# One SBUF region for the weights of all stages, weights loaded and split one stage early, y split in layer C, last projection in one sweep

## The chip, the cores and the metric

The kernel runs on one core of a Trainium2 chip. The metric is device time in microseconds (us) of one execution. Engines are named as in the profile: PE is TensorE, PEld its weight loads, DVE VectorE, ACT ScalarE, POOL GpSimd, SP the engine that issues nearly all DMAs (SPq is its queue of issues).

## What is computed

One step of a two-layer hybrid encoder for a prompt of 2048 rows and a sample of 32 rows, width 1024, in float32. Layer 0 is gated linear attention (GLA) beside sliding-window attention (SWA) with one output projection; layer 1 ("layer C") is a Mamba-2 scan. Cut to what the change touches:

```
# end of layer 0
x1 = x + o @ w_out_ab
# layer 1, per group g of 4 (8 heads of 64, state 128)
h = rms_norm(x1, rms_g[1])
z, xbc, dt = split(h @ w_in_c)            # z: gate, xbc: x, B, C channels
xbc = silu(causal_conv(xbc))
y = ssd_scan(x, B, C, softplus(dt), A) + d_skip * x
y = rms_norm(y * silu(z)) * g_y           # g_y: 2048 factors, one for each row of w_out_c
y_out = x1 + y @ w_out_c                  # 2048 x 1024
```

Every large product is made of three float32r products: each operand is split into a high part (a rounded copy) and a low part (the rest), and high*high + high*low + low*high is summed in PSUM.

## The kernel before

The rows are worked on in NT = 17 tiles: tile 0 is the sample (32 rows), tiles 1 to 16 are prompt tiles of 128 rows. The program is a row of stages with a barrier between them: `setup`, `layer_gla`, `layer_swa`, `layer_c`, `project_c`. In each, every engine has its own instruction stream written out in order; semaphores tie the streams together. `x.t` is the tile, `done(eng, sem, x)` waits until unit x has raised a semaphore.

**End of layer_swa.** For the last tile PE turns the attention output and ends the output projection (L1468); ACT makes the high part of it (L1061), DVE the low part (`ob_low`, L1250); DVE adds the residual in two halves (`residual`, L1258); then follow norm, transposes, the splits of h1, the time step, and the stores. SP reads the last tile's x at L917.

**layer_c** goes over 4 groups x 17 tiles = 68 units. For each group weights of 128x8x768 (`wx`, x/B/C channels) and 128x8x512 (`wz`, gate) come in raw, ACT makes the high part (L1878, L1884) and DVE the low part (L2056, L2061). Group 0's are loaded (L1700, L1704) and split at the start of the stage, in front of the tiles of h (L1708) and the first state (L1736, turned on PE at L2120); those of group g+1 are split in the steps of tiles 14 and 15. In one step of `cur` (with `nxt` and `prv` its neighbours) PE's order is: gate product of `nxt` (24 matmuls, L2137; it waits for `zs_made` of `cur`, since both use one PSUM bank), two of three channel slots (48, L2146), transposes of `prv`'s y (L2176), transposes of x (L2202), B and C products, the third slot, 16 in-chunk products (L2216), the state product (L2223). DVE's order is: sums of `prv`, decays (L1954, from `acb` and `dtk`, loaded by SP after `prv`'s y is stored), convolution taps, activation, then `turned`, which takes `prv`'s y out of PSUM times g_y (L2012), then `scan`: L2025 xdt, L2027, L2028, L2031 xw, L2035 (`m_made`), L2037 xd, L2042, L2044, L2047, L2018 (`zs_made` of `nxt`), L2051 (state). SP stores each y piece (L1727).

**project_c** makes two sweeps over the tiles, one for each half of w_out_c's columns (512). The first half `wc` comes in during layer C, the second is loaded at the stage's start (L2316). ACT and DVE split the weights of a half at the sweep's start (L2339, L2367: 16 pieces each) and, in each sweep, each tile's y (L2331, L2361); PE does 48 matmuls for each tile and half (L2398). The code of this stage and all that the diff touches is below.

## Time and profile before

| | |
|---|---|
| median of 3 runs | 3050.02 us (3048.14 to 3057.54) |
| the profiled execution's own time | 3055.4 us |
| span of its trace | 3053.5 us |
| PE busy | 2790.2 us (91%) |
| DVE busy | 1766.8 us (58%) |
| ACT busy | 1308.5 us (43%) |

The span is the stretch from the first to the last record of the trace; all times of rows below are counted from its start. The end of a matmul is modelled, so PE reads busy through waits shorter than a matmul; the start of the next weight load (PEld) and of the next matmul tell them.

### The profile page before, as it was taken

The page shows a single profiled execution, that of the slowest core. Times are in us where ns is not written, and L with a number is a line of the kernel's source. Part 1 is how long each engine was busy: PE and PEld are TensorE (multiplying, and loading weights), DVE is VectorE, ACT ScalarE, POOL GpSimd, SP SyncE. Part 2 cuts the span into 40 slices and gives each one's busy share as a digit, 9 for nine tenths or more (in the row PEclk, how much of TensorE's full clock was granted, in tenths as well). Part 3 has the DMA queues.
Part 4 walks back from the last instruction along what each step waited for, and adds up shares of the span by engine and source line. Part 5 has one row for each costly group of instructions (what it writes and reads, how often), then busy time and mean ns, then how long its engine had stood idle before and what let it go on. Part 6 is the DMA issues. An engine that isn't in the chain of part 4 may idle for free. (4 is left out here: it accounts for less than half of the span.)

```text
span 3053.5 us, 44872 instructions
## 1 busy us (share of the span) xinstructions
PE 2790.2 (91%) x16154; PEld 2321.7 (76%) x16154; DVE 1766.8 (58%) x4144; ACT 1308.5 (43%) x2635; POOL 45.0 (1%) x165
## 2 busy tenths in 40 slices
PE   6999997888888988499998999999998999699999
PEld 3798886566767766378886888778886888578787
DVE  3344444534444444368888788878887888632322
ACT  3455554433444334234454444544454445321211
POOL 0000000000000000000000000000000000000000
PEclk9999998999999999699998999999998999899999
DMA  5222222322222222533334333433334332154343
GB/s 190 79 88 86 88 88 85 111 78 95 87 101 100 95 81 84 170 102 97 97 101 127 102 97 97 118 115 98 98 105 152 96 96 83 42 204 144 121 145 112
DMA packets 281129, 324.89 MB, mean 106 GB/s; under 512 B 52808, under 2 KB 208971, under 8 KB 276779
## 3 DMA queue, kind: packets, MB, share of 16 engines
q1 hardware_dynamic: 279010, 317.77, 32.7%
q10 hardware_dynamic: 1992, 5.48, 0.5%
q8 instruction: 75, 1.23, 0.2%
q14 instruction: 52, 0.42, 0.0%
HBM read 238.89 MB, written 84.30 MB: 106 GB/s over the span
## 5 line engine op out<-in xcount | busy, mean ns | idle before, releaser
L2146 PE MATMUL bank<-h_high,wx_high 128*128 128x256 f32 (+1 forms) x1536 | 463.5, 302 | 2.4 <-DVE wx_low L2056 2.2
L2146 PE MATMUL bank<-h_high,wx_low 128*128 128x256 f32 (+1 forms) x1536 | 438.3, 285 | 0.0
L2146 PE MATMUL bank<-h_low,wx_high 128*128 128x256 f32 (+1 forms) x1536 | 437.6, 285 | 0.0
L2146 PEld LDWEIGHTS bank<-h_high,wx_high 128*128 128x128 f32 x1536 | 293.9, 191 | 24.7 <-issue 17.1
L2146 PEld LDWEIGHTS bank<-h_high,wx_low 128*128 128x128 f32 x1536 | 293.7, 191 | 17.4 <-issue 14.9
L2146 PEld LDWEIGHTS bank<-h_low,wx_high 128*128 128x128 f32 x1536 | 292.8, 191 | 0.0
L1967 DVE SCALAR_TENSOR_TENSOR conv_acc<-u,convw,conv_acc 128x256 f32<-128x256 f32 (+1 forms) x576 | 247.2, 484 | 13.4 <-ACT conv_acc L1849 11.1
L2137 PE MATMUL bank<-wz_high,h_high 128*128 128x512 f32 (+1 forms) x544 | 225.0, 414 | 4.8 <-DVE wz_low L2061 4.6
L2398 PE MATMUL bank<-wout_high,yT_high 128*128 128x512 f32 (+1 forms) x544 | 212.5, 391 | 6.7 <-DVE wout_low L2367 6.7
L2137 PE MATMUL bank<-wz_high,h_low 128*128 128x512 f32 (+1 forms) x544 | 217.2, 399 | 0.0
L2137 PE MATMUL bank<-wz_low,h_high 128*128 128x512 f32 (+1 forms) x544 | 216.7, 398 | 0.0
L2398 PE MATMUL bank<-wout_high,yT_low 128*128 128x512 f32 (+1 forms) x544 | 212.2, 390 | 0.0
L2398 PE MATMUL bank<-wout_low,yT_high 128*128 128x512 f32 (+1 forms) x544 | 212.2, 390 | 0.0
L715 PE MATMUL bank<-wa_high,hT_high 128*128 128x512 f32 (+5 forms) x544 | 189.8, 349 | 12.1 <-DVE wa_low L572 12.1
L715 PE MATMUL bank<-wa_low,hT_high 128*128 128x512 f32 (+5 forms) x544 | 187.1, 344 | 0.0
L715 PE MATMUL bank<-wa_high,hT_low 128*128 128x512 f32 (+5 forms) x544 | 186.5, 343 | 0.0
L2331 ACT ACTIVATE yT_high<-yT_in 128x2048 fp32r<-128x2048 f32 (+1 forms) x34 | 62.6, 1841 | 274.7 <-PE bank L2398 260.1
L2137 PEld LDWEIGHTS bank<-wz_high,h_high 128*128 128x128 f32 (+1 forms) x544 | 102.6, 189 | 71.3 <-DVE zs L2018 40.6
L2375 DVE TENSOR_TENSOR x_in<-x_in,bank 128x512 f32<-128x512 f32 (+1 forms) x34 | 23.4, 687 | 219.4 <-PE bank L2398 219.4
L2216 PE MATMUL bank<-xdt,ed 128*128 128x128 f32 (+1 forms) x1088 | 136.7, 280 | 4.2 <-DVE ed L2035 4.0
L2216 PEld LDWEIGHTS bank<-xdt,ed 128*128 128x128 f32 (+1 forms) x1088 | 129.0, 190 | 14.6 <-DVE ed L2035 13.7
L1468 PE MATMUL bank<-wout_high_ab,oT_high 128*128 128x512 f32 (+1 forms) x272 | 112.7, 414 | 25.3 <-DVE oT_low L1250 20.6
(294 smaller groups left out, 6060.5 us busy)
## 6 DMA issues: line engine op xcount, KB each, us to landing
h_high<-h1T_high_d SPq DMA_DIRECT2D x64, 512.0 KB, 6.0
h_low<-h1T_low_d SPq DMA_DIRECT2D x64, 512.0 KB, 7.0
acb<-acT SPq DMA_DIRECT2D x64, 512.0 KB, 3.8
yT_in<-yT SPq DMA_DIRECT2D x32, 1024.0 KB, 5.2
yT<-yT_t SPq DMA_DIRECT2D x64, 256.0 KB, 3.6
xin<-in_x_prompt SPq DMA_DIRECT2D x16, 512.0 KB, 3.6
h0T_high_d<-hT_high SPq DMA_DIRECT2D x16, 512.0 KB, 2.7
h0T_low_d<-hT_low SPq DMA_DIRECT2D x16, 512.0 KB, 3.5
```

The source lines that it names most:

```text
L715: ins = M(out, h[x.buf][:, k, 0:x.R], wt[:, k, col:col + n], start=(k == 0 and p == 0), stop=(k == KT - 1 and p == 2))
L1468: ins = M(B_OUT[n][0:x.R, :], y[:, k, 0:x.R], wt[:, k, 512 * n:512 * n + 512], start=(k == 0 and p == 0), stop=(k == KT - 1 and p == 2))
L1967: ins = V.scalar_tensor_tensor(y, ub[:, i, h.c0 + tap:AW + tap], c["convw"][:, tap * CT + ct:tap * CT + ct + 1], y, ALU.mult, ALU.add)
L2137: ins = M(B_Z[0:x.R, :], h[x.par][:, k, x.hoff:x.hoff + x.R], wt[:, k, :], start=(k == 0 and p == 0), stop=(k == KT - 1 and p == 2))
L2146: ins = M(out, wt[:, k, col:col + P], y[h.par][:, k, h.h0:h.h0 + h.n], start=(k == 0 and p == 0), stop=(k == KT - 1 and p == 2))
L2216: ins = M(B_INTRA[n // 4][0:R, (n % 4) * P:(n % 4 + 1) * P], ed[0:R, n, 0:R], xdt[0:R, (n // 2) * P:(n // 2 + 1) * P], start=True, stop=True)
L2331: nc.scalar.activation(yh[x.buf][:, :, 0:x.R], yT[x.buf][:, :, 0:x.R], ACT.Copy).then_inc(s["y_high"], 1)
L2375: V.tensor_tensor(x[0:R, :], x[0:R, :], psum[cur.buf][0:R, :], ALU.add).then_inc(s["sum_made"], 1)
L2398: ins = nc.tensor.matmul(psum[i][0:R, :], y[:, k, 0:R], wt[:, k, :], start=(k == 0 and p == 0), stop=(k == K - 1 and p == 2))
```

## The change

1. One region of 128 x 16384 values (`two_views`: a raw float32 and a float32r view) holds in turn the high parts of GLA's weights with some of its small tiles, SWA's weights, layer C's `wx` high and low with `wz` low, and the high and low parts of the first half of w_out_c.
2. Group 0's `wx` and `wz` of layer C are loaded by SP in SWA's step before last, after the load of the last tile's x; `wx` is split in SWA's `end`: on ACT after `ob_high`, on DVE after `ob_low` and ahead of `residual`. At layer C's start the first state's load is first, then h.
3. In layer C y is split as it leaves PSUM: ACT copies it to `yh` (between the two copies of channel slots), DVE subtracts into `yl`; `turned` moves from ahead of `scan` to behind `m_made`. Two stores a unit in place of one; g_y is folded into w_out_c.
4. In group 3's steps of tiles 15 and 16, ACT and DVE split the first half of w_out_c, 8 pieces a step; behind the second 8 SP loads the second half, ahead of the last state and the last y's stores.
5. project_c makes one sweep: for each tile it reads yh, yl and x1, does both halves, and stores whole rows. The second half's weights are split while tile 0's first half is multiplied.

```diff
@@ layer_swa, SP step / ACT end / DVE end @@
                 residual(n)
+                if m is None:
+                    sp.wait_ge(s["zb_full"], NT)
+                    load_c_weights(sp, a, c, xr, 0)
+                    load_c_gate(sp, a, c, zr, 0)
...
                 ob_high(x)
+                channel_weights_high()
                 x1_squares(x)
...
                 ob_low(x)
+                channel_weights_low()
                 residual(x)
+            def channel_weights_low():
+                for k in range(KT):
+                    dve.wait_ge(c["x_high"], k + 1)
+                    V.scalar_tensor_tensor(xl[:, k, :], xr[:, k, :], c["vec"][:, V_RMS1 + k:V_RMS1 + k + 1],
+                                           xh[:, k, :].bitcast(F32), ALU.mult, ALU.subtract).then_inc(c["x_low"], 1)
@@ layer_c, SP @@
             def store(x):
                 done(sp, s["yT_made"], x)
-                sp.dma_start(d["yT"][x.t][:, 4 * x.g:4 * x.g + 4, 0:x.R], yT[:, :, 0:x.R]).then_inc(s["y_out"], 16)
+                for dst, src in ((d["yh"], yh), (d["yl"], yl)):
+                    sp.dma_start(dst[x.t][:, 4 * x.g:4 * x.g + 4, 0:x.R], src[:, :, 0:x.R].bitcast(F32)).then_inc(s["y_out"], 16)
             def start(first):
-                weights(0)
+                first_state(0)
                 load_pair(1, 0, True)
-                first_state(0)
-                gate_weights(0)
                 load_ac(first, None)
                 load_pair(3, 1, False)
...
                 if cur.last:
+                    if g + 1 == GC:
+                        sp.wait_ge(c["p_low"], DI // P)
+                        sp.dma_start(wc[:, :, :], a["w_out_c"][0].rearrange("(k p) n -> p k n", p=P)[:, :, DM // 2:DM]).then_inc(c["wc_in"], 16)
                     state(g, 1, o["ssd_prompt"])
@@ layer_c, ACT @@
+            def y_high(x, before):
+                done(act, s["ytr_full"], x)
+                done(act, s["y_out"], before, 32)
+                A(yh[:, :, 0:x.R], B_YT[:, :].rearrange("p (k r) -> p k r", k=4)[:, :, 0:x.R], ACT.Copy).then_inc(s["y_high"], 1)
@@ layer_c, DVE @@
-                done(dve, s["ytr_full"], x)
-                done(dve, s["y_out"], before, 16)
-                V.tensor_tensor(yT[:, :, 0:R], B_YT[:, :].rearrange("p (k r) -> p k r", k=4)[:, :, 0:R],
-                                bc(c["vec"][:, V_GY + 4 * g:V_GY + 4 * g + 4], R), ALU.mult).then_inc(s["yT_made"], 1)
+                done(dve, s["y_high"], x)
+                done(dve, s["y_out"], before, 32)
+                V.tensor_tensor(yl[:, :, 0:R], B_YT[:, :].rearrange("p (k r) -> p k r", k=4)[:, :, 0:R],
+                                yh[:, :, 0:R].bitcast(F32), ALU.subtract).then_inc(s["yT_made"], 1)
@@ scan @@
                                 ALU.mult).then_inc(s["m_made"], 1)
+                if before is not None:
+                    turned(before, earlier(before))
                 V.tensor_tensor(heads(xd[0:R, :]), heads(B_XT[0:R, :]), bc(c["dskip"][0:R, g * HPG:(g + 1) * HPG], PC), ALU.mult).then_inc(s["xd_made"], 1)
@@ step @@
-                if prv is not None:
-                    turned(prv, earlier(prv))
                 scan(cur, prv, nxt)
+                if cur.g + 1 == GC and isinstance(cur.t, int) and cur.t >= NT - 2:
+                    out_weights_low(8 * (cur.t - NT + 2), 8 * (cur.t - NT + 3))
+            def out_weights_low(lo, hi):
+                for k in range(lo, hi):
+                    dve.wait_ge(c["p_high"], k + 1)
+                    V.scalar_tensor_tensor(pl[:, k, :], wc[:, k, :], c["vec"][:, V_GY + k:V_GY + k + 1], ph[:, k, :].bitcast(F32),
+                                           ALU.mult, ALU.subtract).then_inc(c["p_low"], 1)
@@ project_c, PE @@
+            def step(x, n):
+                i, R = x.buf, x.R
+                pe.wait_ge(y_in[i], 16 * x.nth2)
+                for n in range(2):
+                    if not x.fixed or x.t >= 2:
+                        pe.wait_ge(s["sum_made"], 2 * (x.t - 2) + n + 1)
+                    wh, wl = w[n]
+                    for k in range(K):
+                        if x.sample and n:
+                            pe.wait_ge(s["w_low"], k + 1)
+                        for p, (y, wt) in enumerate(((yh[i], wh), (yh[i], wl), (yl[i], wh))):
+                            ins = nc.tensor.matmul(B_SUM[i][n][0:R, :], y[:, k, 0:R], wt[:, k, :],
+                                                   start=(k == 0 and p == 0), stop=(k == K - 1 and p == 2))
+                    ins.then_inc(s["sum_full"], 1)
```

**DVE in a step of layer C.** DVE's instructions from the activated channels to the state, before (in both lists `bank` is a PSUM bank, `yT_t` and `yT_low` are the y that leaves it):

```order
L1977 SCALAR_TENSOR_TENSOR conv_acc<-conv_tanh,conv_acc 128x3x256
L2012 TENSOR_TENSOR yT_t<-bank,vec 128x512
L2025 TENSOR_TENSOR xdt<-bank,dtk 128x512
L2027 COPY b_tok<-bank 128x128
L2028 TENSOR_TENSOR cbm<-bank,causal 128x128
L2031 TENSOR_TENSOR xw<-xdt,ed 128x512
L2035 TENSOR_TENSOR ed<-ed,cbm 128x1024
L2037 TENSOR_TENSOR xd<-bank,dskip 128x512
L2042 TENSOR_TENSOR yb<-bank,eac 128x512
L2044 TENSOR_TENSOR ST<-ST,eal 128x512
L2047 TENSOR_TENSOR yb<-yb,xd 128x512
L2018 SCALAR_TENSOR_TENSOR zs<-zs,bank 128x512
```

The same stretch of the changed kernel:

```order
L2041 SCALAR_TENSOR_TENSOR conv_acc<-conv_tanh,conv_acc 128x3x256
L2089 TENSOR_TENSOR xdt<-bank,dtk 128x512
L2091 COPY b_tok<-bank 128x128
L2092 TENSOR_TENSOR cbm<-bank,causal 128x128
L2095 TENSOR_TENSOR xw<-xdt,ed 128x512
L2099 TENSOR_TENSOR ed<-ed,cbm 128x1024
L2076 TENSOR_TENSOR yT_low<-bank,yT_high 128x512
L2103 TENSOR_TENSOR xd<-bank,dskip 128x512
L2108 TENSOR_TENSOR yb<-bank,eac 128x512
L2110 TENSOR_TENSOR ST<-ST,eal 128x512
L2113 TENSOR_TENSOR yb<-yb,xd 128x512
L2082 SCALAR_TENSOR_TENSOR zs<-zs,bank 128x512
```

The y instruction has moved from first place to between `ed` and `xd`; it is ahead of zs in both.

**DVE in the last unit of layer C**, the changed kernel, from the in-chunk weights `ed` to the end of the stage (`region` is the low part of w_out_c's first half, and the unit before ends in the same way with 8 such rows):

```order
L2113 TENSOR_TENSOR yb<-yb,xd 128x512
L2117 TENSOR_TENSOR ST<-ST,bank 128x512
L2127 SCALAR_TENSOR_TENSOR region<-wout_c_raw,vec,region 128x512 x8
L2011 COPY srow<-bank 128x512
L2053 TENSOR_TENSOR yb<-yb,bank 128x2x64 x4
L2057 TENSOR_TENSOR yb<-yb,zs 128x512
```

The same place before:

```order
L2047 TENSOR_TENSOR yb<-yb,xd 128x512
L2051 TENSOR_TENSOR ST<-ST,bank 128x512
L1947 COPY srow<-bank 128x512
L1989 TENSOR_TENSOR yb<-yb,bank 128x2x64 x4
L1993 TENSOR_TENSOR yb<-yb,zs 128x512
```

Eight split instructions stand between the last state and the last sums of y.

**SP at the same place**, the changed kernel, from the last step of layer C to the first loads of project_c:

```order
L1768 DMA yT_low_d<-yT_low 128x512
L1812 DMA wout_c_raw<-in_w_out_c 128x16x512
L1772 DMA out_ssd_prompt<-srow 128x4x128
L1768 DMA yT_high_d<-yT_high 128x512
L1768 DMA yT_low_d<-yT_low 128x512
L1638 UNCONDITIONAL_BRANCH
L2340 UNCONDITIONAL_BRANCH
L2345 DMA yT_high_in<-yT_high_d 128x16x32
L2345 DMA yT_low_in<-yT_low_d 128x16x32
```

The load of w_out_c's second half (4 MB), which stood at project_c's start as L2316, is now issued ahead of the last y's two stores.

## Rows read from the trace of the kernel before

**Rows 1.** The page: busy time, share of the span, instructions.

```profile
PE 2790.2 (91%) x16154; PEld 2321.7 (76%) x16154; DVE 1766.8 (58%) x4144; ACT 1308.5 (43%) x2635; POOL 45.0 (1%) x165
```

**Rows 2.** Chain that ended last: start, us, what (main pieces of project_c).

```profile
2670.27 3.61 DMA yT_in<-yT
...
2676.00 186.68 PE bank L2398 x816
...
2864.26 185.59 PE bank L2398 x816
```

**Rows 3.** Waits, whole span: us in total, times, longest.

```profile
PEld bank L2137 <- DVE zs L2018: 40.6, 56, 0.9
```

**Rows 4.** Timeline, layer C in steady state: start, us, engine, line, count, [idle before].

```profile
1802.02 0.60 PE L2176 MATMUL bank<-ident,yn 128*128 128x128 f32 x4
...
1802.45 0.60 PE L2202 MATMUL bank<-ident,conv_acc 128*128 128x128 f32 x4
...
1802.74 0.69 DVE L2012 TENSOR_TENSOR yT_t<-bank,vec 128x512 f32<-128x512 f32 x1 [1.74 <-PE bank L2176]
...
1803.35 0.68 DVE L2025 TENSOR_TENSOR xdt<-bank,dtk 128x512 f32<-128x512 f32 x1
...
1808.71 1.02 PE L2223 MATMUL bank<-xw,b_tok 128*128 128x512 f32 x2
...
1809.01 0.69 DVE L2018 SCALAR_TENSOR_TENSOR zs<-zs,bank 128x512 f32<-128x512 f32 x1
...
1809.75 0.50 PE L2137 MATMUL bank<-wz_high,h_high 128*128 128x512 f32 x1
...
1811.89 1.65 DVE L1954 TENSOR_SCALAR ed<-acb,dtk 128x128 f32<-128x128 f32 x8
...
1821.11 0.60 PE L2176 MATMUL bank<-ident,yn 128*128 128x128 f32 x4
```

**Rows 5.** Tile acb: its loads' time from issue to landing.

```profile
DMA to landing us min/median/max: 2.9/3.8/8.5
```

**Rows 6.** Timeline: the end of layer_swa and the start of layer_c.

```profile
1218.61 0.33 SPq L917 DMA_DIRECT2D x_t<-in_x_prompt  x1
...
1239.25 0.69 DVE L1250 TENSOR_TENSOR oT_low<-bank,oT_high 128x512 fp32r<-128x512 f32 x1 [3.38 <-ACT oT_high L1061]
...
1245.78 0.69 DVE L1258 TENSOR_TENSOR x_t<-x_t,bank 128x512 f32<-128x512 f32 x1 [1.96 <-PE bank L1468]
...
1263.73 4.87 SPq L1700 DMA_DIRECT2D wout_c<-in_w_in_c  x3
...
1275.68 6.71 ACT L1878 ACTIVATE wx_high<-wout_c,vec 128x768 fp32r<-128x768 f32 x8 [18.11 <-DMA wout_c<-in_w_in_c]
...
1285.37 1.11 PE L2120 MATMUL bank<-ident,s 128*128 128x128 f32 x4 [26.14 <-DMA s<-in_state_ssd]
...
1287.13 7.51 DVE L2056 SCALAR_TENSOR_TENSOR wx_low<-wout_c,vec,wx_high 128x768 fp32r<-128x768 f32 x8
...
1288.29 0.58 PE L2146 MATMUL bank<-h_high,wx_high 128*128 128x288 f32 x1 [1.80 <-DVE wx_low L2056]
...
1294.56 5.39 DVE L2061 SCALAR_TENSOR_TENSOR wz_low<-wz_raw,vec,wz_high 128x512 fp32r<-128x512 f32 x8
```

**Rows 7.** Timeline: the end of layer_c and the start of project_c.

```profile
2639.13 0.68 DVE L2051 TENSOR_TENSOR ST<-ST,bank 128x512 f32<-128x512 f32 x1
...
2655.86 0.69 DVE L2051 TENSOR_TENSOR ST<-ST,bank 128x512 f32<-128x512 f32 x1 [2.50 <-PE bank L2223]
...
2665.90 0.69 DVE L2012 TENSOR_TENSOR yT_t<-bank,vec 128x512 f32<-128x512 f32 x1 [2.02 <-PE bank L2176]
...
2672.70 0.43 SPq L2316 DMA_DIRECT2D wout_c<-in_w_out_c  x1
...
2675.28 4.58 SPq L2295 DMA_DIRECT2D yT_in<-yT  x1
...
2691.34 1.92 ACT L2331 ACTIVATE yT_high<-yT_in 128x2048 fp32r<-128x2048 f32 x1 [6.68 <-DMA yT_in<-yT]
```

More of the change, by code:

```diff
@@ L846, in layer_swa @@
         wdt = sb("wdt", [P, KT, HC])
-        wh, wl = sb("wb_high", [P, KT, DM], F32R), sb("wb_low", [P, KT, DM], F32R)
+        wh, wl = [w["region"][1][:, i * KT * DM:(i + 1) * KT * DM].rearrange("p (k n) -> p k n", k=KT) for i in range(2)]
+        xh, xl, xr, zr = c_weights(w["region"])
         vh, vl = sb("wout_high_ab", [P, KT, DM], F32R), w["wout_low"]
@@ L1584, in layer_swa, with p_weights, layer_c @@
     return s
-def layer_c(nc, a, o, c, d, wc, psum):
+def p_weights(region):
+    n = (DI // P) * (DM // 2)
+    return [region[:, i * n:(i + 1) * n].rearrange("p (k n) -> p k n", k=DI // P) for i in range(2)]
+def layer_c(nc, a, o, c, d, region, wc, psum):
     with ExitStack() as ctx:
@@ L1612, in layer_c @@
         yn = sb("yn", [P, GW])
[L1613 removed]
+        yh, yl = sb("yT_high", [P, 4, P], F32R), sb("yT_low", [P, 4, P], F32R)
         ST = sb("ST", [P, GW])
@@ L1917, in step @@
                     gate(nxt, prv)
-                    if nxt.half is not None and not cur.sample:
-                        channels(nxt.half)
+                if prv is None:
+                    turn = lambda: None
+                else:
+                    turn = lambda: y_high(prv, earlier(prv))
+                if nxt is not None and nxt.half is not None and not cur.sample:
+                    channels(nxt.half, turn)
+                else:
+                    turn()
+                if g + 1 == GC and isinstance(cur.t, int) and cur.t >= NT - 2:
+                    out_weights_high(8 * (cur.t - NT + 2), 8 * (cur.t - NT + 3))
+                if nxt is not None:
                     if nxt.g + 1 < GC and isinstance(nxt.t, int):
@@ L1928, in end @@
                 norm(last)
+                y_high(last, earlier(last))
             steps(act, start, step, end)
@@ L2236, in layer_c, with project_c @@
     return s
-def project_c(nc, a, o, c, d, wc, psum):
+def project_c(nc, a, o, c, d, region, wc, psum):
     with ExitStack() as ctx:
@@ L2280, in steps @@
-        def steps(eng, step):
-            for n in range(2):
-                after = (Unit(n + 1, 0), Unit(n + 1, 1)) if n == 0 else (None, None)
-                step(Unit(n, 0), Unit(n, 1), Unit(n, 2))
-                with eng.Fori(1, NT - 3, 2) as t:
-                    for i in range(2):
-                        step(Unit(n, t + i, 1 + i), Unit(n, t + i + 1, 2 + i), Unit(n, t + i + 2, 3 + i))
-                step(Unit(n, NT - 2), Unit(n, NT - 1), after[0])
-                step(Unit(n, NT - 1), *after)
+        B_SUM = (psum[0:2], psum[2:4])
@@ L2290, in _, with all_tiles @@
+        def all_tiles(eng, step):
+            step(Tile(0), Tile(1))
+            step(Tile(1), Tile(2))
+            with eng.Fori(2, NT - 3, 2) as t:
+                for i in range(2):
+                    step(Tile(t + i, i), Tile(t + i + 1, 1 + i))
+            for t in range(NT - 3, NT):
+                step(Tile(t), Tile(t + 1) if t + 1 < NT else None)
         @block.sync
         def _(sp):
-            def load_y(x):
-                two_before(sp, s["y_low"], x)
-                sp.dma_start(yT[x.buf][:, :, 0:x.R], d["yT"][x.t][:, :, 0:x.R]).then_inc(y_in[x.buf], 16)
@@ L2318, in _ @@
+            def step(x, n):
+                if n is not None:
+                    load(n)
+                sp.wait_ge(s["sum_made"], 2 * x.t + 2)
+                y = o["y_prompt"][0].rearrange("(t r) m -> t r m", r=P)
+                sp.dma_start(o["y_sample"][0] if x.sample else y[x.t - 1], x1[x.buf][0:x.R, :]).then_inc(sum_out[x.buf], 16)
+            load(Tile(0))
+            all_tiles(sp, step)
             for i, dst in enumerate((o["conv_sample"], o["conv_prompt"])):
@@ L2326, in _ @@
         def _(act):
-            def high(x):
-                act.wait_ge(y_in[x.buf], 8 * x.nth2)
-                two_before(act, s["sum_full"], x)
-                nc.scalar.activation(yh[x.buf][:, :, 0:x.R], yT[x.buf][:, :, 0:x.R], ACT.Copy).then_inc(s["y_high"], 1)
-            def weights(n):
-                act.wait_ge((c["wc_in"], s["wc1_in"])[n], 16)
-                if n:
-                    act.wait_ge(s["sum_full"], NT)
-                for k in range(K):
-                    nc.scalar.activation(wh[:, k, :], w[n][:, k, :], ACT.Copy).then_inc(s["w_high"], 1)
-            def step(cur, nxt, then):
-                if nxt is not None:
-                    high(nxt)
-                    if nxt.n > cur.n:
-                        weights(nxt.n)
-            high(Unit(0, 0))
-            weights(0)
-            steps(act, step)
+            act.wait_ge(c["wc_in"], 32)
+            for k in range(K):
+                nc.scalar.activation(w1h[:, k, :], raw[:, k, :], ACT.Copy, scale=c["vec"][:, V_GY + k:V_GY + k + 1]).then_inc(s["w_high"], 1)
         @block.vector
```

189 lines of the change are left out of this document (86 added, 103 removed).

## Prediction, made before the changed kernel was run

> **What bounds the kernel now.** I read the page's busy times first: PE is busy for 91% of the span, no other engine for over 58% [rows 1]. So a change pays only where PE waits, and costs only where it makes PE wait. The chain of waits that ended last reaches back to project_c's start: two blocks of 816 matmuls, 186.68 and 185.59 us, with 1.58 us between them (2676.00 + 186.68 = 2862.68, and the second starts at 2864.26) [rows 2]. PE never starves inside the sweeps. That leaves three places, read from the timeline.
>
> The first is the seam from layer_swa to layer_c: PE idles 26.14 us until the first state has landed, and starts its first real product at 1288.29 [rows 6]. The second is the seam from layer_c to project_c: the last y leaves DVE at 2666.59, PE starts at 2676.00 [rows 2, 7]. The third is inside layer_c, where PE looks full. The table of waits shows PE's weight load held by DVE's `zs` 56 times, 40.6 us in all, 0.73 each [rows 3]. One unit shows how: zs ends at 1809.01 + 0.69 = 1809.70 and the gate product's first matmul starts at 1809.75, though the state product was issued at 1808.71 [rows 4]. So a closed loop sets the 19.09 us of a unit (1802.02 to 1821.11): PE's gate product, two channel slots and y's transposes, then DVE's run from L2012 to zs, then PE again. DVE's 1.74 us of idle ahead of L2012 lies inside this loop; it is PE's part of it, and no slack for what DVE does after it.
>
> **Part 1, wx and wz ahead of layer C.** The 5 MB are issued just behind the load of x at 1218.61; the 3 MB of wx took 1263.73 to 1275.68, 12.0 us, so they are there by about 1231, ahead of their first reader [rows 6]. Behind ob_low, which ends at 1239.94, DVE now splits 8 pieces. ACT needs 6.71 us for 8, DVE 7.51 [rows 6]; DVE starts one ACT piece late, about 1240.2, and ends at 1247.7. The two residual additions behind it (some 1.3 us) end at 1249.0 where they ended at 1246.47. The norm, transposes, stores and barrier of the stage are queued behind them, so layer C starts 2.5 us later: SP's first issue at 1266.2 for 1263.73. ACT's pieces end by 1246, ahead of its next work.
>
> At layer C's start only the first state and h stand before PE. Behind wx they took from 1275.68 to 1285.37, 9.7 us [rows 6]. Alone they also pay a DMA's start-up; no row shows that for this load, it lies between 0 and the 2.9 us in which the fastest acb load was there from issue on [rows 5], and I take 1.7. PE's first product then starts at 1266.2 + 9.7 + 1.7 = 1277.6, not 1288.29: 10.7 us won. Its first slot of 24 matmuls was paced by DVE's 8 splits from 1287.13 to 1294.64. Unpaced, 24 x 288 columns take 2.9 us at 2.4 GHz and 5.8 at 1.2 GHz; PE comes from a long idle, so I take 5.3 for the 6.8 it took, 1.5 won. The gate weights (5.39 us on DVE) are split while h is on its way. Sum **-12.2 us** (bounds -9 to -15).
>
> **Part 2, y split in layer C.** On ACT a copy of about 0.6 us is added per unit; it is released by y's transposes, stands between two copies that wait for PE anyway, and DVE reads it over 3 us later. I cost it at nothing; without that cover it would sit on no loop unless it came later than DVE's `m_made`. The DVE instruction is the same size as the old one, 0.61 us from start to start (1802.74 to 1803.35) [rows 4]. Its place matters. Before, it started 0.12 us after y's transposes ended (1802.62), and ran while PE did x's transposes, 0.43 us behind them: those end at 1803.05, so xdt could have started at 1803.17 and started at 1803.35. Moved behind m_made, xdt starts 0.18 us earlier, and then the 0.61 comes on top, still ahead of zs. So zs, and with it PE's next gate product, is late by 0.61 - 0.18 = 0.43 us in every unit whose loop this is. PE's wait is already positive 56 times [rows 3], so nothing absorbs it: 56 x 0.43 = **+24.1 us**. m_made comes earlier, but nothing waits for that. In the units at a group's end DVE waits for PE's state product (2.50 us at 2655.86) [rows 7], which hides it there. Bounds: 0, if DVE's order does not set zs, and 56 x 0.61 = 34.
>
> SP now stores y behind m_made too, and acb's load is queued behind that store: its issue moves from about 1.4 us after L2012's start to some 3.8 later, near 1808.1. The decays that read it start at 1811.89, in future 1812.3; the median landing of 3.8 us gives 1811.9 [rows 4, 5]. It fits with little left, and DVE's idle of 1.74 us behind the decays takes a late one. Cost 0.
>
> **Part 3, the end of layer C.** In the last two units DVE splits 8 pieces each. The same shape took 5.39 us for 8 (L2061) [rows 6]. Behind the state at 2639.13, where DVE had no idle, come 5.4 us and the moved y's 0.6; behind that at 2655.86 another 5.4. These stand ahead of the sums of y, so the last y is 11.4 us late, and 0.6 more for ACT's copy: 2666.59 + 12.0 = 2678.6. The second half's 4 MB are issued when the second 8 are done, 2656.55 + 6.0 + 5.4 = 2668.0, ahead of the last y's stores. What queues behind such a load is in rows 7: issued at 2672.70, and tile 2's y, issued at 2675.28, was there for ACT only at 2691.34. In those 18.6 us about 6.5 MB moved, 0.35 MB/us. Here 4.2 MB of weights, 0.26 of state and 0.52 of y need 14.2 us, with some 0.9 to signal: 2683.1, and the load of project_c about 1.2 us later, 2684.3, for 2670.27. Had y's stores not to wait for the 4 MB, the 3.7 us from L2012's end to that load (2666.59 to 2670.27) would give 2682.5. I take 2684.3.
>
> The Trainium skill, page "DMA: Bandwidth & Descriptors", section "Queues, rings and completion order", says that on each DMA engine descriptors are consumed in ring order, though completion is not strictly first-in first-out. By that rule the stores pay 1.8 us for the weights ahead of them; the trace agrees with it in tile 2's late y.
>
> **Part 4, one sweep.** Tile 0 now needs two loads in small pieces for one of 3.61 us [rows 2]; bounds 3.7 and 7.2, I take 5.2, since they overlap. The weights are ready, so the first matmul is at 2684.3 + 5.3 = 2689.6, not 2676.00: +13.6. The matmuls are the same 1632; the seam of 1.58 between the sweeps goes. The second half's splits (16 x 0.67 = 11 us) run from the stage's start while PE loads and does the first half of tile 0. The last store is twice as big, +0.3. Sum of parts 3 and 4 **+12.3 us** (bounds +7 to +18). The y splits of 1.9 us each on ACT that go were hidden: PE did not wait in the sweeps.
>
> **The sum** is -12.2 + 24.1 + 12.3 = +24.2 us. It is made against the profiled execution's own 3055.4 (span 3053.5), giving 3079.6; the runs' median, 3050.02, is 5.4 lower, so 3074.
>
> **Rivals.**
> (a) The loop term is absent: zs ends no later, since the true release of the gate product is another. For it: the page shows PE without idle in steady layer C. Against: in rows 4 the product starts 0.05 us after zs. Then 3050 + 0.1: no change.
> (b) Faster: DVE's 1.74 us of idle ahead of L2012 is real slack and the move frees it, so that zs comes early enough for the wait of 0.73 to vanish, 56 x up to 0.6 = -34, in place of +24: about 3050 - 12 - 34 + 12 = 3016; half of it 3033. It decides if xdt can start 0.43 us or more before L2012 did; PE's order speaks against it, as x's transposes stand behind y's.
> (c) Worse: acb or its partner land more than 1.5 us after 1812.3, that is over 5.7 us from issue (the maximum is 8.5 [rows 5]). With 0.5 us in each of 60 units, +30: about 3104.
>
> **Numbers.** The forecast 0.68, its own range 3064 to 3084 by the bounds of head and tail; (a) 0.15; (b) 0.07; (c) 0.10. A difference within 0.3% (3041 to 3059) is about what the measurement can't tell from none. The range 3046 to 3092 leaves out (b) and most of (c). Faster 0.07, same 0.17 (all of (a), and a forecast with a small loop term), slower 0.76.
>
> **What would show it.** A unit of steady layer C of 19.5 us; DVE's y between ed and xd; PEld's wait for zs 0.43 longer; layer C's first product some 10 us earlier while x1 in SWA's end is 2.5 late; between the last two units of layer C two blocks of 5.4 us on DVE; project_c's first load about 14 us later relative to layer C's last gate product; 1632 matmuls without a gap. The prediction is wrong if the unit stays at 19.1 us, or if PE is held by the decays.

## The result, and the profile after

The changed kernel takes 3072.99 us, the median of 4 runs (3068.89 to 3075.74); the kernel before took 3049.08 in the 4 runs made beside it. The ratio is 1.0061, 95% interval 1.0048 to 1.0074: slower by 18.6 us (14.6 to 22.6), or 0.6%. The medians stand 23.9 us apart, since one of the four runs before, 3057.54, lies above the others and a median leaves it out. The profiled execution took 3073.06 us, its span is 3071.2 for 3053.5, or +17.7. The prediction was 3074, range 3046 to 3092.

The page's line of busy times, after; it answers to [rows 1]:

```profile
PE 2788.2 (91%) x16154; PEld 2317.8 (75%) x16154; DVE 1691.0 (55%) x4110; ACT 1283.9 (42%) x2669; POOL 45.4 (1%) x165
```

PE does as much as before (2788.2 us for 2790.2), so the time is waiting. Where it went is read by walking through the trace from mark to mark. The marks are DVE's oT_low in the last SWA tile, the first and the last `zs` of layer C, the last y, and PE's first product in project_c:

| stretch | before | after | difference | forecast |
|---|---|---|---|---|
| start to oT_low | 1239.25 | 1236.46 | -2.8 | 0 |
| oT_low to the first zs | 70.99 | 58.72 | -12.3 | -12.2 |
| first to last zs | 1328.29 | 1349.80 | +21.5 | +24.1 |
| last zs to the end of the last y | 28.06 | 36.61 | +8.6 | +12.0 |
| last y to project_c's first load | 3.68 | 7.07 | +3.4 | +2.0 |
| load to the first product | 5.73 | 5.29 | -0.4 | -0.4 |
| first product to the end | 377.5 | 377.2 | -0.3 | -1.3 |

The first line is no effect of the edit. The changed kernel is 4.1 us ahead by tile 3 of SWA, of which 3.0 arise in one stretch of 44.2 us before and 41.2 after, where the granted clock of TensorE had a mean of 0.92 in the kernel before and of 1.00 in the changed one. 1.3 are lost again ahead of oT_low.

The table of waits, after (engine and line, releaser, total us, times, longest); the second row answers to [rows 3]:

```profile
DVE xdt L2089 <- PE bank L2273: 122.2, 65, 7.9
...
PEld bank L2208 <- DVE zs L2082: 61.1, 56, 1.2
...
DVE ed L2018 <- DMA dtk<-dtok: 37.1, 39, 1.9
...
PE bank L2208 <- DVE zs L2082: 15.3, 53, 0.4
```

PE's weight load waits 61.1 us for zs, not 40.6, again in 56 units: 0.37 us a unit more, where 0.43 was the sign. The matmul's wait of 15.3 us in the last row falls into the same waits and doesn't come on top. The third row is new: DVE's decays wait for the load of dtk, 39 times, while 122.2 us of DVE's waiting for PE ahead of xdt are left.

One steady unit, after, from the timeline; it answers to [rows 4]:

```profile
1793.28 0.60 PE L2247 MATMUL bank<-ident,yn 128*128 128x128 f32 x4
...
1793.72 0.60 PE L2273 MATMUL bank<-ident,conv_acc 128*128 128x128 f32 x4
...
1794.36 0.69 DVE L2089 TENSOR_TENSOR xdt<-bank,dtk 128x512 f32<-128x512 f32 x1 [1.66 <-PE bank L2273]
...
1796.14 1.23 DVE L2099 TENSOR_TENSOR ed<-ed,cbm 128x1024 f32<-128x1024 f32 x1
...
1797.29 0.68 DVE L2076 TENSOR_TENSOR yT_low<-bank,yT_high 128x512 fp32r<-128x512 f32 x1
...
1799.98 1.02 PE L2294 MATMUL bank<-xw,b_tok 128*128 128x512 f32 x2
...
1800.62 0.69 DVE L2082 SCALAR_TENSOR_TENSOR zs<-zs,bank 128x512 f32<-128x512 f32 x1
...
1801.36 0.50 PE L2208 MATMUL bank<-wz_high,h_high 128*128 128x512 f32 x1 [0.36 <-DVE zs L2082]
...
1812.73 0.60 PE L2247 MATMUL bank<-ident,yn 128*128 128x128 f32 x4
```

The y instruction (L2076) now stands behind m_made (L2099) and takes 0.60 us of the way to zs. From y's transposes xdt starts after 1.08 us (1793.28 to 1794.36), where it took 1.33 [rows 4]; zs starts after 7.34 us, where it took 6.99. The unit is 19.45 us here. Over the 53 of 67 steps from zs to zs that don't lie at the change of groups, the mean is 19.374 us, for 18.978 before.

The seam into layer C, after; it answers to [rows 6]:

```profile
1236.46 0.69 DVE L1286 TENSOR_TENSOR oT_low<-bank,oT_high 128x512 fp32r<-128x512 f32 x1 [3.38 <-ACT oT_high L1090]
...
1237.28 7.52 DVE L1292 SCALAR_TENSOR_TENSOR region<-region_raw,vec,region 128x768 fp32r<-128x768 f32 x8
...
1244.72 1.27 DVE L1300 TENSOR_TENSOR x_t<-x_t,bank 128x512 f32<-128x512 f32 x2
...
1262.75 0.40 SPq L1777 DMA_DIRECT2D s<-in_state_ssd  x1
...
1266.44 0.90 PE L2191 MATMUL bank<-ident,s 128*128 128x128 f32 x3 [8.19 <-DMA s<-in_state_ssd]
...
1275.14 0.85 PE L2217 MATMUL bank<-h_high,region 128*128 128x288 f32 x2 [7.59 <-DMA h_low<-h1T_low_d]
```

(`region_raw` holds the raw `wx` here, `region` its high and low parts.) The eight splits (L1292) take 7.52 us on DVE, ahead of the residual. SP's first issue comes 26.3 us behind oT_low, where it took 24.5, and PE's first channel product 12.4 us behind that issue, where it took 24.6.

The end of layer C, after; it answers to [rows 2, 7]:

```profile
2646.18 5.38 DVE L2127 SCALAR_TENSOR_TENSOR region<-wout_c_raw,vec,region 128x512 fp32r<-128x512 f32 x8
...
2666.34 5.38 DVE L2127 SCALAR_TENSOR_TENSOR region<-wout_c_raw,vec,region 128x512 fp32r<-128x512 f32 x8
...
2671.75 0.39 SPq L1812 DMA_DIRECT2D wout_c_raw<-in_w_out_c  x1
...
2680.90 0.69 DVE L2076 TENSOR_TENSOR yT_low<-bank,yT_high 128x512 fp32r<-128x512 f32 x1 [2.70 <-ACT yT_high L1933]
...
2682.00 0.51 SPq L1768 DMA_DIRECT2D yT_low_d<-yT_low  x1
...
2688.66 0.56 SPq L2345 DMA_DIRECT2D yT_high_in<-yT_high_d  x1
...
2693.94 1.06 PE L2408 MATMUL bank<-region,yT_high_in 128*32 128x512 f32 x2 [4.63 <-DMA yT_low_in<-yT_low_d]
```

Both blocks of splits stand there, 5.38 us each. The second covers a wait of 0.75 us for the exported state that DVE had before. DVE's wait of 2.50 us for PE's state product [rows 7] is gone too, but no block covers it: it stood behind the first and ahead of the second. The products that it waited for are, before and after:

```profile
2650.89 3.78 PE L2216 MATMUL bank<-xdt,ed 128*128 128x128 f32 x16 [0.80 <-DVE ed L2035]
2654.46 1.29 PE L2223 MATMUL bank<-xw,b_tok 128*128 128x512 f32 x2
```

```profile
2662.64 2.05 PE L2287 MATMUL bank<-xdt,ed 128*128 128x128 f32 x16 [0.97 <-DVE ed L2099]
2664.53 1.02 PE L2294 MATMUL bank<-xw,b_tok 128*128 128x512 f32 x2
```

The sixteen in-chunk products took 3.6 us before, at a granted clock of 0.50 (1.2 GHz), and 1.9 us after, at 1.00 (2.4 GHz). Before, PE had idled 6.86 us ahead of that unit's transposes; after, 12.75 us. The transposes ran at the lower clock in both (1.09 us for four, 0.60 in a steady unit). PE was thus done 2.0 us sooner behind DVE's in-chunk weights, and the moved y gives DVE 0.6 us more to do in that time. Together they take up the 2.50 us.

### The profile page after: what moved, and what is told of

The parts are those of the page before. It is cut to its first block and busy times, and to the rows that moved or that the text cites. A ratio compares the mean times of both kernels' runs of the same rounds, so it can differ in the third digit from the quotient of the medians.

```text
span 3071.2 us, 44706 instructions
## 1 busy us (share of the span) xinstructions
PE 2788.2 (91%) x16154; PEld 2317.8 (75%) x16154; DVE 1691.0 (55%) x4110; ACT 1283.9 (42%) x2669; POOL 45.4 (1%) x165
## 5 line engine op out<-in xcount | busy, mean ns | idle before, releaser
L2217 PE MATMUL bank<-h_high,region 128*128 128x256 f32 (+1 forms) x3072 | 589.6, 292 | 7.8 <-DMA h_low<-h1T_low_d 7.6
L2217 PEld LDWEIGHTS bank<-h_high,region 128*128 128x128 f32 x3072 | 488.7, 191 | 45.6 <-issue 29.6
L2217 PE MATMUL bank<-h_low,region 128*128 128x256 f32 (+1 forms) x1536 | 436.9, 284 | 0.0
L2217 PEld LDWEIGHTS bank<-h_low,region 128*128 128x128 f32 x1536 | 292.1, 190 | 0.0
L2208 PE MATMUL bank<-wz_high,h_high 128*128 128x512 f32 (+1 forms) x544 | 224.8, 413 | 19.9 <-DVE zs L2082 15.3
L2208 PE MATMUL bank<-region,h_high 128*128 128x512 f32 (+1 forms) x544 | 216.7, 398 | 0.0
L739 PE MATMUL bank<-region,hT_high 128*128 128x512 f32 (+5 forms) x544 | 189.7, 349 | 12.1 <-DVE wa_low L596 12.1
L739 PE MATMUL bank<-region,hT_low 128*128 128x512 f32 (+5 forms) x544 | 186.5, 343 | 0.0
L1462 PE MATMUL bank<-region,h0T_high 128*128 128x512 f32 (+1 forms) x544 | 180.1, 413 | 2.5 <-DMA h0T_low<-h0T_low_d 2.5
L2408 PE MATMUL bank<-region,yT_high_in 128*128 128x512 f32 (+1 forms) x544 | 169.3, 393 | 4.6 <-DMA yT_low_in<-yT_low_d 4.6
L2208 PEld LDWEIGHTS bank<-wz_high,h_high 128*128 128x128 f32 (+1 forms) x544 | 102.6, 189 | 91.9 <-DVE zs L2082 61.1
L2287 PEld LDWEIGHTS bank<-xdt,ed 128*128 128x128 f32 (+1 forms) x1088 | 128.2, 189 | 13.4 <-DVE ed L2099 12.1
L2018 DVE TENSOR_SCALAR ed<-acb,dtk 128x128 f32<-128x128 f32 (+1 forms) x544 | 110.9, 276 | 37.1 <-DMA dtk<-dtok 37.1
```

The source lines that it names most:

```text
L739: ins = M(out, h[x.buf][:, k, 0:x.R], wt[:, k, col:col + n], start=(k == 0 and p == 0), stop=(k == KT - 1 and p == 2))
L1462: ins = M(out, h[:, k, 0:x.R], wt[:, k, col:col + 512], start=(k == 0 and p == 0), stop=(k == KT - 1 and p == 2))
L2018: ins = V.tensor_scalar(ed[0:R, h, 0:R], acb[0:R, h, 0:R], dtk[0:R, HPG + h:HPG + h + 1], 0.0, ALU.subtract, ALU.min)
L2208: ins = M(B_Z[0:x.R, :], h[x.par][:, k, x.hoff:x.hoff + x.R], wt[:, k, :], start=(k == 0 and p == 0), stop=(k == KT - 1 and p == 2))
L2217: ins = M(out, wt[:, k, col:col + P], y[h.par][:, k, h.h0:h.h0 + h.n], start=(k == 0 and p == 0), stop=(k == KT - 1 and p == 2))
L2287: ins = M(B_INTRA[n // 4][0:R, (n % 4) * P:(n % 4 + 1) * P], ed[0:R, n, 0:R], xdt[0:R, (n // 2) * P:(n // 2 + 1) * P], start=True, stop=True)
```

## Experiments

Each kernel is compared with runs of the kernel before on its own chip. The kernels e6, e7, e9, e10 and e11 ran once each, so their total times carry little, and the stretches of their traces are what is read. Layer C's length from first to last zs varies by some 4 us among kernels that share its loop (1349.8, 1351.5, 1353.2, 1353.4, 1354.0, 1354.4), so the mean of the 53 steady units and the stretches between marks are what is read.

### The place of y in DVE's order

**e4_before_y_moved**: the kernel before, one instruction moved.

```diff
                 activated(h)
-                if prv is not None:
-                    turned(prv, earlier(prv))
                 scan(cur, prv, nxt)
...
                                 ALU.mult).then_inc(s["m_made"], 1)
+                if before is not None:
+                    turned(before, earlier(before))
```

> The kernel before with one edit: its y instruction moved from ahead of xdt to behind m_made. No ACT copy, no second store, no early weights. Theory: the unit goes from 18.98 to 19.37 us, 53 to 56 x 0.39 = 21 us more than the kernel before, about 3070. Rival (ACT's copy or the 17 MB more of writes cost the time in the loop): no change, 3049.

Measured: unit 19.336 us, ratio 1.0061 (1.0037 to 1.0085). One moved instruction gives the whole slowdown of the loop; neither ACT's copy nor the added writes are needed for it. (y's store, and with it the load of acb and dtk behind it, comes later here too: the decays wait 25 times, 12.6 us in all. e2_load_first below shows that such waits cost the changed kernel nothing.)

**e1_y_first**: the changed kernel with y back in its old place, and ACT's copy kept.

```diff
+                if prv is not None:
+                    turned(prv, earlier(prv))
                 scan(cur, prv, nxt)
...
-                if before is not None:
-                    turned(before, earlier(before))
```

> The changed kernel with DVE's y instruction back ahead of xdt, where it stood before; ACT's copy stays. Theory (DVE's order between PE's x transposes and zs sets the unit): DVE now has to wait for ACT's copy of y, 0.12 us to hand over and 0.50 to 0.60 of copy, before its own 0.61, so xdt starts some 1.45 us behind the end of y's transposes, for 0.73 in the kernel before: unit 18.98 + 0.72 = 19.70 us for 19.37 in the changed kernel, and 56 x 0.33 = 18 us more, about 3091. Rival (the place of the instruction is the fault, and the old place is simply better): unit 18.98, about 3051. Rival (the added copy or the added 17 MB written are the fault, the place is none): no change, 3073.

Measured: unit 19.667, ratio 1.0113 (1.0088 to 1.0139), median 3095.46 on a chip where the kernel before took 3060.04. DVE's y and xdt in its timeline:

```profile
1805.76 0.69 DVE L2076 TENSOR_TENSOR yT_low<-bank,yT_high 128x512 fp32r<-128x512 f32 x1 [2.68 <-ACT yT_high L1933]
...
1806.36 0.68 DVE L2089 TENSOR_TENSOR xdt<-bank,dtk 128x512 f32<-128x512 f32 x1
```

The unit is close to the 19.70 expected. DVE waits 2.68 us for ACT's copy and only then does y. Once y is split over two engines its old place is worse than the new one.

**e3_y_late**: the changed kernel with y behind zs, and acb's load ahead of y's stores.

```diff
-                if prv is not None:
-                    store(prv)
                 if nxt is not None:
                     load_ac(nxt, cur)
+                if prv is not None:
+                    store(prv)
...
                 if nxt is not None:
                     gate(nxt)
+                if before is not None:
+                    turned(before, earlier(before))
                 done(dve, s["sup_full"], x)
```

> The changed kernel with DVE's y instruction behind zs, ahead of the state's addition, and the load of acb and dtk ahead of y's stores on SP. Theory (0.60 us of DVE work ahead of zs is paid in each unit, and the one behind zs is not): the unit falls from 19.37 to about 18.8 us (the 0.60 goes and nothing comes back ahead of xdt), 56 x 0.57 = 32 us less, about 3041, below the kernel before. Rival (PE itself is the bound just under 18.98): unit 18.98, about 3051. Rival (the added writes or ACT's copy lengthened the unit): no change, 3073.

Measured: unit 18.807, median 3045.52 for 3060.04 before, ratio 0.9959 (0.9945 to 0.9973): this version is faster than the kernel before. It is 33 us under e2_load_first (below, 3078.87 on the same chip), which differs from it in y's place alone; 32 were expected for that move. PE's weight load still waits for zs 56 times, 29.1 us in all.

**e5_before_y_late**: the same two moves in the kernel before, where y came from ahead of the scan. SP's, not shown, is that of e3_y_late.

```diff
-                if prv is not None:
-                    turned(prv, earlier(prv))
                 scan(cur, prv, nxt)
...
                 if nxt is not None:
                     gate(nxt)
+                if before is not None:
+                    turned(before, earlier(before))
```

> The kernel before with its y instruction moved from ahead of xdt to behind zs, and the load of acb and dtk ahead of y's store on SP; nothing else. Theory (work ahead of zs is paid, work behind it is not; before, 0.18 us of y's 0.60 stood in the way of xdt): unit 18.98 to 18.80 us, 53 to 56 x 0.18 = 10 us less than the kernel before, ratio 0.997. Rival (the gain of the late y in the changed kernel came from something else that only that kernel has): unit stays at 18.98, ratio 1.000.

Measured: unit 18.809, as expected, and layer C is 10.2 us shorter in the trace (1318.1 for 1328.3), of which 1.5 come back between the last zs and the end. The ratio is 0.9983 (0.9974 to 0.9993), a gain of 2 to 8 us. Another 1.0 us is lost at the seam into layer C (71.95 for 70.99), where the two programs are the same, and the traces' spans differ by 7.8 us. The unit is settled; the timed gain is below the 10 us expected, and why is not shown beyond this.

**e12_zs_early**: e8_all (below) with zs two instructions earlier.

```diff
+                if nxt is not None:
+                    gate(nxt)
                 dve.wait_ge(s["st_new"], x.st_before)
                 cw(V.tensor_tensor(heads(ST[:, :]), ...
...
                 cw(V.tensor_tensor(yb[0:R, :], yb[0:R, :], xd[0:R, :], ALU.add))
-                if nxt is not None:
-                    gate(nxt)
```

> e8_all with DVE's zs instruction moved two instructions ahead, before the state's decay and y's second addition, 1.3 us of DVE work. Theory (zs alone holds PE's gate product): PE's wait for zs (29.1 us of weight loads in e3_y_late, 56 times, up to 0.8) goes, the unit falls by 0.5 us to 18.3, 28 us less than e8_all, ratio 0.9835. Rival (PE's state product behind the same instructions, or PE's own work, is the bound right behind): unit 18.7, within 6 us of e8_all.

Measured: unit 18.805, ratio 0.9928 (0.9910 to 0.9946), for 18.810 and 0.9931 in e8_all. The theory fell. The same place in both timelines, first e3_y_late:

```profile
1810.05 0.69 DVE L2082 SCALAR_TENSOR_TENSOR zs<-zs,bank 128x512 f32<-128x512 f32 x1
...
1810.09 1.02 PE L2294 MATMUL bank<-xw,b_tok 128*128 128x512 f32 x2
...
1810.79 0.19 PEld L2208 LDWEIGHTS bank<-wz_high,h_high 128*128 128x128 f32 x1 [0.51 <-DVE zs L2082]
...
1811.18 0.39 PE L2208 MATMUL bank<-region,h_high 128*128 128x512 f32 x1
```

and e12_zs_early:

```profile
1807.15 0.68 DVE L2080 SCALAR_TENSOR_TENSOR zs<-zs,bank 128x512 f32<-128x512 f32 x1
...
1808.65 1.02 PE L2299 MATMUL bank<-xw,b_tok 128*128 128x512 f32 x2
...
1809.09 0.19 PEld L2213 LDWEIGHTS bank<-wz_high,h_high 128*128 128x128 f32 x1 [0.24 <-issue]
...
1809.74 0.39 PE L2213 MATMUL bank<-region,h_high 128*128 128x512 f32 x1
```

Here zs ends at 1807.83, 1.3 us ahead of the weight load, whose row names no releaser but "issue"; in the whole unit (1789 to 1811) no matmul and no weight load shows a wait for another engine. Yet from the state product to the second gate matmul it is 1.09 us in both (1810.09 to 1811.18, 1808.65 to 1809.74). So the 0.52 us a unit that e3_y_late shows as a wait for zs cost nothing: 18.81 us is PE's own time for a unit.

### The late load of acb and dtk

**e2_load_first**: the changed kernel with SP's half of e3_y_late alone.

```diff
-                if prv is not None:
-                    store(prv)
                 if nxt is not None:
                     load_ac(nxt, cur)
+                if prv is not None:
+                    store(prv)
```

> The changed kernel with the load of acb and dtk issued ahead of y's stores on SP. Theory (the late load is absorbed by DVE's idle time ahead of xdt): DVE's 37.1 us of waiting for dtk go, its wait for PE ahead of xdt grows by as much, the unit stays at 19.37 us and the time at 3073 within 3. Rival (the late load is what lengthened the unit): unit back to 19.0, about 3052.

Measured: unit 19.350, ratio 1.0060 (1.0036 to 1.0084). The wait for dtk is gone from the table and DVE's wait for PE ahead of xdt is 161.1 us for 122.2, 38.9 more for 37.1 less. The late load was absorbed.

**e11_y_late_load_behind**: the changed kernel with DVE's half alone.

```diff
-                if before is not None:
-                    turned(before, earlier(before))
...
                 if nxt is not None:
                     gate(nxt)
+                if before is not None:
+                    turned(before, earlier(before))
```

> The changed kernel with y behind zs, but y's stores still ahead of the load of acb and dtk on SP. Theory (a load that is too late for DVE's idle is paid): the load is issued about 1 us behind y, some 3.5 us later in the unit than in the changed kernel, where it came in time or up to 1.9 us late; DVE has 1.75 us of idle ahead of xdt, so the decays are 2 us or more late past it and the unit is 20 us or more: over 3090 us. Rival (DVE's other idle takes it): 18.8 us, as with the load first.

Measured: 3193.79 us in one run. Over the 53 steady units the mean is 21.5. From the table of waits:

```profile
DVE ed L2018 <- DMA dtk<-dtok: 196.7, 59, 5.2
...
PEld bank L2273 <- DVE conv_acc L2041: 95.4, 31, 3.6
```

acb's load is issued 2.7 us behind the start of zs (1802.76, 1800.11), in the changed kernel 1.3 us ahead of it (1799.33, 1800.62). The load comes 3.9 us later in the unit than in the changed kernel and is no longer absorbed: the unit is 2.7 us longer than in e3_y_late (18.81), which differs in the place of the load alone, and PE now also waits for the convolution behind the decays (95.4 us; 22.9 in the changed kernel). Rival (c)'s mechanism is real; the changed kernel, whose decays wait up to 1.9 us, stops short of it.

### The seam into layer C

**e9_head_undone**: the changed kernel without the early loads and splits in SWA; both stand in layer C's start as before (the splits, not shown, move as the loads do).

```diff
-                if m is None:
-                    sp.wait_ge(s["zb_full"], NT)
-                    load_c_weights(sp, a, c, xr, 0)
-                    load_c_gate(sp, a, c, zr, 0)
...
             def start(first):
+                load_c_weights(sp, a, c, xr, 0)
+                load_pair(1, 0, True)
                 first_state(0)
-                load_pair(1, 0, True)
+                load_c_gate(sp, a, c, zr, 0)
```

> The changed kernel with its first edit undone: wx and wz of the first group are loaded and split in layer C again, as in the kernel before. Theory (12 us won at this seam): from ob_low's start in the last SWA tile to layer C's first zs 71.0 us as in the kernel before, for 58.7 in the changed one; the rest of the kernel unchanged, so 12 us more, about 3085. Rival (the early 5 MB disturb SWA's end so that nothing is won net of it): under 3 us more.

Measured: from oT_low to the first zs 71.17 us, as expected, and 3088.72 us in one run. The gain is this edit's. Its size is good to about 1 us: the stretch is 71.0 to 72.0 us in the four kernels without the edit and 58.7 to 59.5 in the eight that have it unaltered.

### The end of layer C

**e6_weights_later**: the second half's load leaves layer C.

```diff
-                    if g + 1 == GC:
-                        sp.wait_ge(c["p_low"], DI // P)
-                        sp.dma_start(wc[:, :, :], a["w_out_c"][0]...)
...
             load(Tile(0))
+            sp.dma_start(raw[:, :, :], a["w_out_c"][0]...)
             all_tiles(sp, step)
```

> The changed kernel with the second half's 4 MB issued in the last projection behind the load of tile 0's y, not in layer C. DVE's splits stay where they are. Theory (the last y's stores and the first load of the projection stand behind 4 MB on the same queue): from the end of the last y to the projection's first load 3.7 us as in the kernel before, for 7.07 in the changed one, and PE finds the second half's weights in time for tile 0 within 2 us: 2 to 3.4 us less, about 3070. Rival (the delay of 7.07 has another source, two stores in place of one): 7 us stay, no gain.

Measured: 4.53 us from the last y to the load, for 7.07; the first product 5.36 behind it and the end 377.3 behind that, so PE found its weights. The gain is 2.5 us, within the 2 to 3.4 expected, but the stretch is not the 3.7 us of before: the other 0.8 belong to the second store. It is issued 0.4 us behind the first and lands 2.9 us after its issue; the single store before landed after 2.4. The whole, 3073.3, hides this under the spread of layer C (1353.2 here, 1349.8 in the changed kernel).

**e7_splits_in_gaps**: e6, and the low splits placed in DVE's waits.

```diff
                 if prv is not None:
                     variance(prv)
+                if tail:
+                    out_weights_low(0, 2)
...
                 if prv is not None:
                     norm(prv)
+                if tail:
+                    out_weights_low(2, 5)
...
-                if cur.g + 1 == GC and isinstance(cur.t, int) and cur.t >= NT - 2:
-                    out_weights_low(8 * (cur.t - NT + 2), 8 * (cur.t - NT + 3))
...
+                if nxt is None:
+                    out_weights_low(5, 8)
                 done(dve, s["sup_full"], x)
...
                 variance(last)
+                out_weights_low(8, 12)
                 norm(last)
+                out_weights_low(12, DI // P)
                 turned(last, earlier(last))
```

> The same, and the 16 low splits of the first half on DVE put piece by piece where DVE waits in the last two units: behind the variance, behind the norm, ahead of the state's addition. Theory (the two blocks of 5.38 us add 8.6 us between the last zs and the last y, since DVE's own waits took only 3.3 of them): from the last zs to the end of the last y 29 us, for 36.6 in the changed kernel and 28.1 in the kernel before, so 7 to 8 us less than with the weights moved alone, about 3062. Rival (ACT's copies of the pieces or PE set the last y): under 3 us less.

Measured: 30.42 us from the last zs to the end of the last y, for 36.61: 6.2 gained, 0.7 of it given back in project_c (377.96 to the end). That is less than the 7 to 8 expected, and 3070.61 us is not the 3062. The expectation took the 2.50 us of wait for covered by the splits. e4_before_y_moved, which has no splits there, shows otherwise:

```profile
2676.65 0.69 DVE L2053 TENSOR_TENSOR ST<-ST,bank 128x512 f32<-128x512 f32 x1
```

The wait is gone there too, and its sixteen products took 1.9 us. In e5_before_y_late, where they took 3.6 us, 1.78 us of the wait are left.

**e10_weights_behind_y**: the 4 MB in layer C, but issued behind the last y's stores.

```diff
-                    if g + 1 == GC:
-                        sp.wait_ge(c["p_low"], DI // P)
-                        sp.dma_start(wc[:, :, :], a["w_out_c"][0]...)
...
             steps(sp, start, step, store)
+            sp.wait_ge(c["p_low"], DI // P)
+            sp.dma_start(wc[:, :, :], a["w_out_c"][0]...)
```

> The changed kernel with the 4 MB issued in layer C still, but behind the last y's two stores. Theory (transfers of one queue are served in the order in which they were issued): the last y lands in time, so the projection's first load is issued 3.7 us behind its end, but this load stands behind 4 MB, and PE's first product comes 12 us or more behind it, for 5.28: 5 to 9 us more than the changed kernel. Rival (the queue shares its engines among transfers, order is none): the load of 0.5 MB is there within 7 us and the time falls by 2 us.

Measured: 3086.44 us, 13.4 more than the changed kernel for 5 to 9 expected; 8.0 of the 13.4 arise ahead of the place from which the load was moved, where the two programs are the same. SP's issues and PE's first product in its timeline:

```profile
2688.92 0.69 DVE L2075 TENSOR_TENSOR yT_low<-bank,yT_high 128x512 fp32r<-128x512 f32 x1 [2.70 <-ACT yT_high L1932]
...
2690.50 0.46 SPq L1814 DMA_DIRECT2D wout_c_raw<-in_w_out_c  x1
...
2696.08 0.56 SPq L2344 DMA_DIRECT2D yT_high_in<-yT_high_d  x1
2696.69 8.44 SPq L2344 DMA_DIRECT2D yT_low_in<-yT_low_d  x1
...
2708.18 1.06 PE L2407 MATMUL bank<-region,yT_high_in 128*32 128x512 f32 x2 [11.45 <-DMA yT_low_in<-yT_low_d]
```

PE's first product comes 12.1 us behind the issue of the load that stands behind the 4 MB, as expected, for 5.3 us in the changed kernel. The issue of that load's second half alone lasts 8.44 us, for 1.43 there, so part of the delay is already seen on SP. But the last y, issued ahead of the 4 MB, holds the next stage's load until 6.47 us after its end, for 4.53 where no 4 MB follow. The landing of its second store shows why: 4.9 us after its issue, for 2.9 in e6_weights_later. Half of the expectation failed: being issued first did not keep the stores clear of what came behind.

The Trainium skill, page "DMA: Bandwidth & Descriptors", section "Queues, rings and completion order", has descriptors consumed in ring order on each DMA engine, and completion not strictly first-in first-out. The late product agrees with the first. For what a later transfer costs an earlier one the section gives no size; the 2.0 us on the stores are this run's.

### All together

**e8_all**: e3_y_late, e7's tail, and two of the eight splits in SWA's end behind the norm of x1.

```diff
-                channel_weights_low()
+                channel_weights_low(0, 6)
                 residual(x)
                 variance_x1(x)
                 norm_x1(x)
+                channel_weights_low(6, KT)
```

> The changed kernel with y late and the load first (its unit was 18.81 us), the second half's 4 MB issued in the last projection, DVE's 16 low splits spread over its waits in the last two units, and two of its 8 splits in SWA's end put behind the norm of x1. Theory (the terms add up): 8 us less in the tail (6.2 by the spread, 2.5 by the weights, 0.7 back in the projection) and 1.7 less at SWA's end than with the late y alone, whose ratio to the kernel before was 0.9959: ratio 0.9927, some 22 us under the kernel before. Rival (the tail's gain is lost again in the projection's waits): ratio 0.9959.

Measured: median 3035.63 for 3057.26 before, ratio 0.9931 (0.9913 to 0.9949): 21 us faster than the kernel before. Unit 18.810; seam 56.92; last zs to last y 30.5; on to the load 4.5. The terms add up. With e12_zs_early it is the fastest kernel of the study, the two within each other's interval.

## Why the prediction was right, and where it was not

**Direction, and the step that decides it.** DVE's 0.60 us ahead of zs was charged in every steady unit and nothing took it back, but for the part by which xdt came earlier: e4 shows it alone, e3 shows it removed. Forecast 0.43 a unit in 56 units, 24.1 us; measured 0.396 over 53 units, 21.0 us, and 0.5 in the other fourteen steps.

**The reading under that step was half wrong.** "PE's wait is already positive 56 times, so nothing absorbs it" took all 0.73 us of [rows 3] for waiting. e12 shows that about 0.5 of them (29.1 us over 56 units) are PE's own. Before, PE was held only 18.98 - 18.81 = 0.17 us a unit; the excess over 29.1 us is 11.5 in [rows 3] and 32.0 after (0.21 and 0.57 a unit; the units say 0.17 and 0.57). The true wait was small but above zero, and a slowdown is then charged in full, so the forecast survived. A forecast of a gain would not have: rival (b)'s 34 us could never have been more than 10, as e5's unit shows. That the true wait was above zero at all, the 0.73 us did not show.

**Seam into layer C.** -12.2 forecast, -12.3 measured, by partly offsetting errors: SWA's end 1.8 later for 2.5, the wait to the first product 12.2 shorter for 13.2, the stretch behind it to zs 1.9 shorter for 1.5.

**End of layer C.** The term "the last y is 11.4 us late" and 0.6 for ACT was oversized: 8.6 measured. The two blocks cost their 5.4 us each, and ACT's copy 0.7. What the term left out is DVE's own waiting in the last unit. The moved y's 0.6 us fell into the wait of 2.50 us, which stood in [rows 7]; the rest of that wait went because PE's products ran at 2.4 GHz in place of 1.2 GHz, which no edit was meant to do, and 0.75 us of wait were covered by the second block. With PE at 1.2 GHz there, as before, some 1.9 us of the wait would be left by this reckoning (an estimate, 2.50 less the 0.6; e5 shows 1.78), so near 2 us of the shortfall are the clock's. Why the clock was higher there stays open: it was so in e4 as well, without splits. The queueing was undersized, 3.4 for 2.0, as two stores cost 0.8 more than one. In the last stage the seam of 1.58 us went as forecast, but the matmuls took 0.6 more (372.86 for 372.27) and what follows the last of them 0.7 more.

**Sum.** The terms give +20.5 for +24.2. With the 2.8 us that arose ahead of the change, the traces differ by 17.7, and the runs side by side by 18.6 (14.6 to 22.6), so a step of 24.2 us was too large by about a quarter. That 3074 stands 1 us from 3072.99 is in part luck: the profiled execution before had lost some 3 us to the clock in SWA and stood 5.4 above the median to which the sum was moved, while the profiled one after stood at its median.

**Rivals.** (a) fell by e4. (b) fell by the unit of 19.37 and was bounded wrongly. (c) did not happen (e2) but its mechanism did in e11.

## What to carry to other kernels

Cost a moved instruction by what stands behind it in its engine's order and who is released there. Where PE runs nearly full, 0.6 us of DVE's work ahead of the instruction that releases PE cost 0.57 us in each of 53 units, 30 us, of which 21 are the loss against its old place; behind that instruction it cost nothing. Before a wait is counted as time to be won, release it earlier once and see whether the unit shrinks. And where work is put on an engine in a tail, subtract the waits that stand behind it there, and look at the granted clock in those rows: a wait for PE can come or go with it.

## What the runs showed of the hardware

A weight load that stands behind another product can show about half a microsecond of "wait" for an operand and cost nothing: 29.1 us over 56 units in e3_y_late, none in e12_zs_early, at the same 18.81 us.

Two stores of 0.5 MB in all were later by 2.0 us when a 4 MB load was issued right behind them on the same queue (the second landed 4.9 us after its issue, for 2.9). A load of small pieces issued behind that 4 MB let PE start 6.8 us later (12.1 for 5.3).

The same sixteen 128x128 products took 3.6 us at a granted clock of 0.50 and 1.9 us at 1.00, and a wait of 2.50 us on DVE came and went with that.
